# Split products side by side in the recurrence, and half-height products in the latent scores, in a two-block kernel on one core

## Chip, core and metric

The kernel runs on one core of a Trainium2 chip. Its time is the device time of the whole program in microseconds (us). Five engines work beside each other: PE (TensorE) multiplies matrices, ACT (ScalarE) and DVE (VectorE) do the elementwise work, POOL (GpSimd) here only rounds weights, SP (SyncE) issues transfers. They wait for each other by semaphores.

## What is computed

Two blocks, one after the other, on 512 tokens of 1024 features. The first holds a gated mixer and a chunked attention. The second, which the change touches, has two branches side by side: a gated recurrence over 8 heads and latent attention over 8 heads.

```python
def hgrn2_recurrence(q, k, v, log_f):
    ...
    b = jnp.cumsum(log_f, axis=3)
    q_in = q * jnp.exp(b)
    k_in = k * jnp.exp(-b)
    k_out = k * jnp.exp(b_last - b)
    scores = jnp.einsum('nbhtk,nbhsk->nbhts', q_in, k_in)
    scores = jnp.where(causal, scores, 0.0)
    o_intra = jnp.einsum('nbhts,nbhsv->nbhtv', scores, v)
    def step(state, inp):
        o_inter = jnp.einsum('bhtk,bhkv->bhtv', q_n, state)
        state = state * dec_n[..., None] + jnp.einsum('bhsk,bhsv->bhkv', k_n, v_n)
...
def mla_branch(cq, ckv, kr, mz, q_a_g, w_uq, kv_a_g, w_ukv):
        s = (jnp.einsum('bqhd,bkhd->bhqk', qn, k_nope)
             + jnp.einsum('bqhr,bkr->bhqk', qp, k_pe)).astype(jnp.float32) * scale
```

Behind the recurrence stand a root-mean-square norm of each head (`hg_norm_g`) and a gate silu(hz). Queries and keys of the latent attention have a plain part of 128 features and a rotated part of 64; the rotated key is one for all heads.

## The kernel before

**Split operands.** Every product is made of rounded parts. An operand x is written as hi + lo, and `mm3` adds hi·hi, lo·hi and hi·lo into one bank: three matmuls. ACT rounds the hi of a weight (a "cut", `whi`), POOL subtracts the lo (`wlo`), through a ring of four slots. A weight slab is 8 k-steps of three matmuls with 512 columns.

**The recurrence, a round a head.** In round r PE runs the slabs hq r, hf r, mz r-1, hz r, and between their k-steps the small work of head s = r-1: in hq the transposes of the keys (`hg_keys`) and from k = 4 the four blocks of scores (`hg_block`), in hf the square sums of head s-1 (`hg_square`) and the updates of the state (`hg_updates`, 3 products of 128 columns), in hz the outputs (`hg_outputs`, 4 products with the scores and 3 with the states, of 128 columns each, into bank 3). The order is written out by hand.

DVE runs, for each round: the lo of the squares of head r-2 (`hsqlo`), then `hg_stage` of head r-1 (`hktlo`, eight predicated copies that mask the scores out of the banks into `hs`, `hslo`, the states `hst`, then the norm and the gate of head r-2, `hstlo`), then `hg_project` of head r (running sums, decays, products, and the lo parts, of which `hqxlo` lets PE begin the blocks of scores and `hqblo` is the last). ACT runs beside it: the square of head r-2 from bank 3 (`ho`) and its rounding, a cut, silu of hz and mz (`hz`, `mzg`, behind a table load), `hkthi`, a cut, `hshi` (behind the masks), and so on down to the exponentials of `hg_project` and the hi parts. Both engines take their instructions strictly in this order. The last block of scores also waits for `mzg`.

**The passage.** After head 7 the six slabs dn project the latent inputs. ACT squares five of them into `dsq`, DVE adds them, PE sums over features (`tok`, in the first four k-steps of slab g0 0). DVE turns the rotated key (`turn`, four `cross`, `sum`, written to `mt`), and makes diagonals (`ddiag`) of the inverse roots, which PE spreads over the rows (`wide`). ACT rounds the turned key (`kp`), cuts, and then makes the gate `mcg`, for which PE's slab pa 0 waits.

**The latent scores** (`ml_scores`). For each head and each of four tiles of 128 queries PE adds three matmuls of the plain part and two of the rotated part: `mqp` with the hi and with the lo of the key `mkp`. `mqp` holds on 64 rows the hi, on the other 64 the lo of the rotated query; `mkp` holds the key twice. The widths are 128, 256, 384 and 512 keys.

Of the kernel before, what the change touches and what calls it, by code (L numbers as in the profile page):

```python
# [28 lines left out]
P = 128  # L29
# [17 lines left out]
DN_BANK = (1, 0, 2, 5, 4)  # L47
# [95 lines left out]
def build(nc, xt, w, vecs, ws, bs, relx, fins, consts, masks_hg, masks_ml, xs, rel_tab, tk, out):  # L143
    ctx = ExitStack()
    with ctx:
# [77 lines left out]
        with ExitStack() as scope:  # L223
# [18 lines left out]
            hqbs = [sb(n, [P, 2, TT - 1, P], F32R, scope) for n in ("hqbhi", "hqblo")]  # L242
# [4 lines left out]
            hss = [sb(n, [P, S], F32R, scope) for n in ("hshi", "hslo")]  # L247
# [11 lines left out]
        hv = [u[:, 0:KT, :].rearrange("p h (t v) -> p h t v", v=P) for u in (yhi, ylo)]  # L259
        with ExitStack() as scope:  # L260
# [126 lines left out]
        dnV = steps("dn_dve", ["q1", "q2", "k1"] + ["turn", "cross0", "cross1", "mean", "inv", "cross2", "cross3", "sum", "diag", "kplo"]  # L387
# [6 lines left out]
        mrA = steps("mr_act", ["hi0", "hi1"], MH // 2)  # L394
# [3 lines left out]
        msP = steps("ms_pe", ["s"], MH)  # L398
# [105 lines left out]
        def _(pe):  # L504
# [8 lines left out]
            def slab(name, i, dst, rhs, first=True, last=True, between=None, tiles=None, offset=0, heads=None,  # L513
# [3 lines left out]
                for k in ks:  # L517
# [5 lines left out]
                    b = [t[:, k, :] for t in rhs]  # L523
# [272 lines left out]
            def hg_block(s, t):  # L796
                if t == 0:
                    pe.wait_ge(hpV.sem, hpV.at("qlo", s))
                    if s >= 1:
                        pe.wait_ge(htV.sem, htV.at("far1", s - 1))  # L800
                if t == 2 and s >= 1:
                    pe.wait_ge(mzA.sem, mzA.at("z", s - 1))
                keys = [u[:, t * P:(t + 1) * P] for u in hkos]
                if t < TT - 1:
                    return mm3(bank[5 + t][:, 0:CROSS + P], keys, [u[:, t, HC:] for u in hqxs], True, True)
                mm3(bank[5][:, CROSS + P:S], keys, [u[:, t, HC:HX] for u in hqxs], True, True)
                return mm3(bank[6][:, CROSS + P:CROSS + 2 * P], keys, [u[:, t, HX:] for u in hqxs], True, True)
# [32 lines left out]
            def hg_outputs(s, k):  # L840
                if k % 2 == 0:
                    return
                t = k // 2
                cols = slice(t * P, (t + 1) * P)
# [4 lines left out]
                last = mm3(bank[3][:, cols], [u[:, s, t, :] for u in hv], [u[:, cols] for u in hss], True, t == 0)  # L849
# [1474 lines left out]
```

## Time and profile before

| what | us |
|---|---|
| device time, median of 3 runs | 1290.8 (1290.31 to 1291.3) |
| the profiled execution, device time | 1290.74 |
| its span | 1288.9 |
| PE busy | 1279.2 |
| DVE, ACT, POOL busy | 726.0, 689.4, 498.9 |
| granted clock of TensorE over the span | 0.999 |

A timeline has one line for an instruction: start and duration in us, engine, line, operation, out<-in with sizes, count, and in brackets the idle time just before it and what ended that. PE's matmuls overlap, since each is pipelined: what one costs is the distance to the next start. The same holds, by a little, for DVE and ACT. Names of tiles without their number: mcg is the gate's tile, wide the spread roots.

### The profile page before, as it was taken

How to read it: one execution, taken by the hardware profiler on the slowest of the kernel's cores; microseconds unless marked ns; L12 is line 12 of the kernel's file. 1: busy time of each engine (PE TensorE's matmuls, PEld its weight loads, DVE VectorE, ACT ScalarE, POOL GpSimd, SP SyncE). 2: the span in 40 equal slices, each digit the busy share in tenths (PEclk: the TensorE clock that was granted, in tenths of full speed). 3: DMA queues.
4: the chain of work that ended last, by engine and by line, in shares of the span. 5: the costliest groups of instructions: out<-in, count | busy, mean ns of one | idle time of the engine just before them, and what ended most of it. 6: DMA issues, size and time to landing. Idle time of an engine off the chain costs nothing.

```text
span 1288.9 us, 16219 instructions
## 1 busy us (share of the span) xinstructions
PE 1279.2 (99%) x6297; PEld 1073.6 (83%) x6297; DVE 726.0 (56%) x1321; ACT 689.4 (53%) x1031; POOL 498.9 (39%) x207
## 2 busy tenths in 40 slices
PE   9999999999999999999999999999999999999998
PEld 7888888888887888888888888888878888888886
DVE  6656556552138456565768377777656556642442
ACT  5535544543235657666447577777655545462422
POOL 4553433434444332322335534434333333334530
PEclk9999999999999999999999999999999999999999
DMA  5732332324332232332243322222223222225411
GB/s 176 274 119 95 91 98 86 103 87 164 98 101 95 86 105 69 98 97 65 66 160 99 115 82 66 82 82 66 82 82 101 72 88 74 91 99 204 163 57 66
DMA packets 42589, 132.32 MB, mean 103 GB/s; under 512 B 6992, under 2 KB 9744, under 8 KB 42000
## 3 DMA queue, kind: packets, MB, share of 16 engines
q1 hardware_dynamic: 36416, 115.36, 28.0%
q10 hardware_dynamic: 6096, 15.92, 3.5%
q8 instruction: 50, 0.82, 0.3%
q14 instruction: 27, 0.22, 0.1%
HBM read 124.97 MB, written 10.49 MB: 105 GB/s over the span
## 4 chain that ended last, share of the span: by engine, by line
PE 93%; DVE 4%; ACT 1%; DMA 1%; issue 1%; POOL 0%; SPq 0%; DVEq 0%; ACTq 0%
PE banks L509 28%; PE banks L511 28%; PE banks L510 28%; PE banks L716 2%; PE banks L708 1%; PE banks L697 1%; DVE ylo L1748 1%; DMA raw<-w 1%; PE banks L623 1%; PE banks L936 1%; DVE nfull L1744 1%; ACT whi L1097 0%; PE banks L968 0%; PE banks L967 0%; DVE acc L1612 0%
## 5 line engine op out<-in xcount | busy, mean ns | idle before, releaser
L499 POOL TENSOR_TENSOR wlo<-raw,whi 128x1024 fp32r<-128x1024 f32 (+2 forms) x198 | 487.9, 2466 | 718.2 <-ACT whi L1097 717.8
L509 PE MATMUL banks<-hhi,whi 128*128 128x512 f32 x736 | 292.9, 398 | 0.2 <-DVE hlo L1795 0.2
L511 PE MATMUL banks<-hlo,whi 128*128 128x512 f32 x736 | 287.2, 390 | 0.0
L510 PE MATMUL banks<-hhi,wlo 128*128 128x512 f32 x736 | 287.1, 390 | 0.0
L1097 ACT ACTIVATE whi<-raw 128x1024 fp32r<-128x1024 f32 (+2 forms) x198 | 205.3, 1038 | 148.8 <-PE banks L511 86.7
L509 PE MATMUL banks<-yhi,whi 128*128 128x512 f32 x464 | 182.8, 394 | 0.7 <-ACT mcg L1471 0.5
L511 PE MATMUL banks<-ylo,whi 128*128 128x512 f32 x464 | 180.9, 390 | 0.0
L510 PE MATMUL banks<-yhi,wlo 128*128 128x512 f32 x464 | 180.7, 389 | 0.0
L511 PEld LDWEIGHTS banks<-hlo,whi 128*128 128x128 f32 x736 | 138.2, 188 | 29.3
L509 PEld LDWEIGHTS banks<-hhi,whi 128*128 128x128 f32 x736 | 138.5, 188 | 25.4 <-DVE hlo L1795 1.0
L510 PEld LDWEIGHTS banks<-hhi,wlo 128*128 128x128 f32 x736 | 138.6, 188 | 24.5
L509 PEld LDWEIGHTS banks<-yhi,whi 128*128 128x128 f32 x464 | 87.1, 188 | 22.7 <-issue 3.0
L511 PEld LDWEIGHTS banks<-ylo,whi 128*128 128x128 f32 x464 | 87.1, 188 | 18.5
L510 PEld LDWEIGHTS banks<-yhi,wlo 128*128 128x128 f32 x464 | 87.2, 188 | 17.8
L509 PE MATMUL banks<-whi,yhi 128*128 128x512 f32 x192 | 76.3, 397 | 0.5 <-POOL wlo L499 0.5
L511 PE MATMUL banks<-wlo,yhi 128*128 128x512 f32 x192 | 74.8, 389 | 0.0
L510 PE MATMUL banks<-whi,ylo 128*128 128x512 f32 x192 | 74.7, 389 | 0.0
L1236 ACT ACTIVATE sc<-sc,sm 128x128 f32<-128x128 f32 (+1 forms) x64 | 35.1, 550 | 26.3 <-DVE sm L1809 26.3
L1704 DVE TENSOR_TENSOR mt<-mt,sz 128x512 f32<-128x512 f32 x16 | 26.3, 1641 | 37.8 <-ACT sz L1179 37.5
L509 PEld LDWEIGHTS banks<-whi,yhi 128*128 128x128 f32 x192 | 36.1, 188 | 9.1 <-issue 0.8
L510 PEld LDWEIGHTS banks<-whi,ylo 128*128 128x128 f32 x192 | 36.1, 188 | 7.6 <-issue 0.5
L511 PEld LDWEIGHTS banks<-wlo,yhi 128*128 128x128 f32 x192 | 36.0, 188 | 7.6
(389 smaller groups left out, 2177.4 us busy)
## 6 DMA issues: line engine op xcount, KB each, us to landing
raw<-w SPq DMA_DIRECT2D x193, 512.0 KB, 3.5
rel_tab<-relx ACTq DMA_DIRECT2D x1, 4096.0 KB, 19.5
tab<-rel_tab SPq DMA_DIRECT2D x16, 224.0 KB, 3.5
x<-xt ACTq DMA_DIRECT2D x1, 2048.0 KB, 8.7
x_kept<-x ACTq DMA_DIRECT2D x1, 2048.0 KB, 7.4
parts_kept<-mcg SPq DMA_DIRECT2D x8, 256.0 KB, 4.3
mgt<-parts_kept SPq DMA_DIRECT2D x8, 256.0 KB, 3.7
x<-x_kept ACTq DMA_DIRECT2D x1, 2048.0 KB, 8.3
```

The costliest lines, as they stand in the source:

```text
L499: nc.gpsimd.tensor_tensor(lo[:, begin:width], raw[:, n % 2, begin:width], f32(hi[:, begin:width]), ALU.subtract).then_inc(lo_done, 1)
L509: nc.tensor.matmul(dst, a[0], b[0], start=first, stop=False)
L510: nc.tensor.matmul(dst, a[1], b[0], start=False, stop=False)
L511: return nc.tensor.matmul(dst, a[0], b[1], start=False, stop=last)
L623: nc.tensor.matmul(mixes[q][:, t, :, :], vhi[:, t, cols], wts[:, q, :, :], start=True, stop=False)
L697: done = nc.tensor.matmul(banks[:, c:c + QW[t]], a[rows, t * P:(t + 1) * P], b[rows, 0:QW[t]], start=first, stop=last)
L708: last = nc.tensor.transpose(banks[:, c:c + P], sc[:, q, of:of + P], ident)
L716: last = nc.tensor.matmul(bank[AO[i][q]][:, k * P:S], av[q][:, i, k, :], p[:, q, AK[q][k]:AK[q][k] + KW[k]], start=k == 0 and p is phi, st ...
L936: last = nc.tensor.transpose(bank[b][:, c:c + P], msc[:, QO[t] + k * P:QO[t] + (k + 1) * P], ident)
L1097: nc.scalar.activation(parts(slab)[0][:, begin:width], raw[:, n % 2, begin:width], ACT.Copy).then_inc(hi_done, 1)
L1236: e = nc.scalar.activation(row, row, ACT.Exp, bias=sm[:, q, 1, t:t + 1], accum_out=sm[:, q, 2, t:t + 1])
L1704: V.tensor_tensor(mt[:, q, :], mt[:, q, :], sz[:, q, :], ALU.mult).then_inc(uzV.did(f"y{q}"), 1)
```

## The change

In the recurrence the hi and lo parts of the moving operand now lie side by side in one tile (`hv`, `hss`, `hqbs`), 256 columns, so that one matmul with the hi of the other side makes two halves, and a second one adds lo·hi into the first half. The halves are added afterwards: for the states by three new adds on DVE, for the outputs by `hg_low` (ACT copies the second half to `hb`) and `hg_sum` (DVE adds the first); square and norm read `hb` in place of the bank. The outputs use banks 3 and 5, so the blocks of scores stand in another order and block 0 waits for the sum; some dn slabs have other banks. In the passage the sums over features move from g0 into dn 5, and DVE's order changes. In the latent scores the product with the lo of the key is made on the 64 rows of the query's hi alone for the tiles 3, 2 and 1, at the end of the head, with tile 3 on one half of the rows and 2 and 1 on the other; ACT writes a second copy of the hi (`mqd`) for that.

```diff
 def hg_scores(r, k):
+                if k == 4:
+                    pe.wait_ge(hpV.sem, hpV.at("qlo", s))
+                    if s >= 1:
+                        pe.wait_ge(htV.sem, htV.at("far1", s - 1))
+                    hg_block(s, 1)
+                if k == 5:
+                    hg_block(s, 3, slice(CROSS, CROSS + P))
+                if k == 6:
+                    if s >= 1:
+                        pe.wait_ge(hoV.sem, hoV.at("sum", s - 1))
+                    hg_block(s, 0)
+                if k == 7:
+                    hg_block(s, 3, slice(0, CROSS))
+                    if s >= 1:
+                        pe.wait_ge(mzA.sem, mzA.at("z", s - 1))
+                    hg_block(s, 2).then_inc(htP.did("scores"), 1)
...
 def hg_updates(s, k):
-                last = mm3(bank[4][:, t * P:(t + 1) * P], [u[:, t, :] for u in hkts], [u[:, s, t, :] for u in hv], True,
-                           True)
+                values = hv[s // TT][:, s % TT, t, :, :]
+                nc.tensor.matmul(update_pairs[t], hkts[0][:, t, :], values, start=True, stop=False)
+                last = nc.tensor.matmul(update_pairs[t][:, 0:P], hkts[1][:, t, :], values[:, 0, :], start=False, stop=True)
...
 def hg_outputs(s, k):
+                    pe.wait_ge(htV.sem, htV.at("st3", s))
                     if s >= 1:
-                        pe.wait_ge(hoV.sem, hoV.at("norm", s - 1))
+                        pe.wait_ge(hoV.sem, hoV.at("sum", s - 1))
+                nc.tensor.matmul(to, values[:, 0, :], hss[:, t, :, :], start=True, stop=False)
+                last = nc.tensor.matmul(to[:, 0:P], values[:, 1, :], hss[:, t, 0, :], start=False, stop=t == 0)
...
+                    nc.tensor.matmul(to, hsts[0][:, t - 1, :], hqbs[:, s % 2, t - 1, :, :], start=False, stop=False)
+                    last = nc.tensor.matmul(to[:, 0:P], hsts[1][:, t - 1, :], hqbs[:, s % 2, t - 1, 0, :], start=False,
+                                            stop=True)
...
 def down_sums(k):  # now between the steps of slab dn 5
+                if k not in (2, 3, 6, 7):
+                    return
...
 def ml_scores(r):
                     nc.tensor.matmul(to, mqp[:, r % 2, cols], mkp[:, 0, keys], start=False, stop=False)
-                    last = nc.tensor.matmul(to, mqp[:, r % 2, cols], mkp[:, 1, keys], start=False, stop=True)
+                    if t == 0:
+                        nc.tensor.matmul(to, mqp[:, r % 2, cols], mkp[:, 1, keys], start=False, stop=True)
+                for t, q_part, rows in ((3, mqp[:, r % 2, :], own), (2, mqd, other), (1, mqd, other)):
+                    cols, keys, to = spots[t]
+                    last = nc.tensor.matmul(to, q_part[rows, cols], mkp[rows, 1, keys], start=False, stop=True)
...
+            def hg_low(u):
+                act.wait_ge(htP.sem, htP.at("o", u))
+                act.wait_ge(hpV.sem, hpV.at("four", min(u + 1, HH - 1)))
+                if u >= 1:
+                    act.wait_ge(hoV.sem, hoV.at("norm", u - 1))
+                for got, to in zip(out_split, hb_parts):
+                    low = nc.scalar.activation(to, got[:, :, 1, :], ACT.Copy)
...
 def hg_square(u):
-                act.wait_ge(htP.sem, htP.at("o", u))
-                nc.scalar.activation(ho[:, 0, :], bank[3], ACT.Square).then_inc(hoA.did("sq"), 1)
+                act.wait_ge(hoV.sem, hoV.at("sum", u))
+                nc.scalar.activation(ho[:, 0, :], hb[:, :], ACT.Square).then_inc(hoA.did("sq"), 1)
...
+                        twin = slice(ROPE * (1 - q), ROPE * (2 - q))
+                        nc.scalar.activation(mqd[twin, :], mt1[rows, 0, :], ACT.Copy).then_inc(mrA.did(f"twin{q}"), 1)
...
+            def hg_sum(u):
+                dve.wait_ge(hoA.sem, hoA.at("low", u))
+                for got, to in zip(out_split, hb_parts):
+                    last = V.tensor_tensor(to, got[:, :, 0, :], to, ALU.add)
...
 def hg_stage(s):
+                    dve.wait_ge(htV.sem, htV.at(f"half{n + 1}", s))
+                    V.tensor_tensor(hst[:, n, :], got[:, P:2 * P], hst[:, n, :], ALU.add).then_inc(htV.did(f"st{n + 1}"), 1)
...
 def hg_norm(u):
-                V.scalar_tensor_tensor(ho[:, 0, :], bank[3], cols("hg_g", 1)[0], ho[:, 1, :], ALU.mult,
+                V.scalar_tensor_tensor(ho[:, 0, :], hb[:, :], cols("hg_g", 1)[0], ho[:, 1, :], ALU.mult,
```

In a round of the recurrence, ACT goes from the last hi part of a projection to the keys. Before:

```order
L1403 ACTIVATE hqbhi<-hqb 128x384 [waits hp_dve]
L1325 ACTIVATE ho<-banks 128x512 [waits ht_pe,ho_dve]
L1328 ACTIVATE hsqhi<-ho 128x512 [waits hp_dve,ho_act]
L1097 ACTIVATE whi<-raw 128x1024 [waits slab_used,raw_loaded0]
L1340 ACT_TABLE_LOAD [waits ho_dve]
L1340 ACTIVATE hz<-banks 128x512 [waits slab_used]
L1344 ACTIVATE mzg<-banks 128x512 [waits slab_used]
L1350 ACTIVATE hkthi<-banks 128x384 [waits ht_pe]
L1097 ACTIVATE whi<-raw 128x1024 [waits slab_used,raw_loaded1]
L1357 ACTIVATE hshi<-hs 128x512 [waits ht_pe,ht_dve]
```

After (hb is the running sum's tile, used again for the outputs; hss holds both parts of hs):

```order
L1441 ACTIVATE hqbs<-hqb 128x3x128 [waits hp_dve]
L1355 ACTIVATE hb<-banks 128x256 [waits ho_dve,hp_dve,ht_pe]
L1355 ACTIVATE hb<-banks 128x256
L1125 ACTIVATE whi<-raw 128x1024 [waits slab_used,raw_loaded0]
L1362 ACTIVATE ho<-hb 128x512 [waits ho_dve]
L1365 ACTIVATE hsqhi<-ho 128x512 [waits hp_dve,ho_act]
L1377 ACT_TABLE_LOAD [waits ho_dve]
L1377 ACTIVATE hz<-banks 128x512 [waits slab_used]
L1381 ACTIVATE mzg<-banks 128x512 [waits slab_used]
L1387 ACTIVATE hkthi<-banks 128x384 [waits ht_pe]
L1125 ACTIVATE whi<-raw 128x1024 [waits slab_used,raw_loaded1]
L1394 ACTIVATE hss<-hs 128x4x128 [waits ht_pe,ht_dve]
```

Two copies stand ahead of the cut, and the square (ho) and its rounding now stand behind it, waiting for DVE. On DVE, the end of a projection and the begin of the next stage. Before:

```order
L2012 TENSOR_TENSOR hqxlo<-hqx,hqxhi 128x4x192 [waits hp_act]
L2015 TENSOR_TENSOR hqblo<-hqb,hqbhi 128x384 [waits hp_act]
L1912 TENSOR_TENSOR hsqlo<-ho,hsqhi 128x512 [waits ho_act]
L1929 TENSOR_TENSOR hktlo<-banks,hkthi 128x384 [waits ht_act]
L1944 COPY_PREDICATED hs<-hm,banks 128x384 [waits ht_pe]
```

After:

```order
L2067 TENSOR_TENSOR hkolo<-hd,hkohi 128x512 [waits hp_act]
L2069 TENSOR_TENSOR hqxlo<-hqx,hqxhi 128x4x192 [waits hp_act]
L1964 TENSOR_TENSOR hb<-banks,hb 128x256 [waits ho_act]
L1964 TENSOR_TENSOR hb<-banks,hb 128x256
L2074 TENSOR_TENSOR hqbs<-hqb,hqbs 128x3x128 [waits hp_act]
L1959 TENSOR_TENSOR hsqlo<-ho,hsqhi 128x512 [waits ho_act]
L1982 TENSOR_TENSOR hktlo<-banks,hkthi 128x384 [waits ht_act]
```

The two adds of the outputs' halves stand between hqxlo and the last lo part.

In the passage to the latent part, DVE from the sums of squares to the rounded key. Before (mt is the turned key, rt the sums over features, which wait for PE):

```order
L2082 TENSOR_TENSOR dsq<-dsq 128x512 [waits dn_act]
L2085 TENSOR_TENSOR mt<-banks,mm 128x512 [waits slab_used,ld_mm]
L2043 TENSOR_TENSOR mt<-banks,mm 32x512 x2
L2089 TENSOR_SCALAR rt<-banks 128x4 [waits dn_pe]
L2089 TENSOR_SCALAR rt<-banks 128x4
L2092 RECIPROCAL rt<-rt 128x8 [waits dn_dve]
L2043 TENSOR_TENSOR mt<-banks,mm 32x512 x2
L2047 TENSOR_TENSOR mt<-mt 128x512 [waits dn_dve]
L2096 TENSOR_TENSOR ddiag<-cst,rt 128x1024 [waits dn_act]
L2101 TENSOR_TENSOR mkp<-mt,mkp 128x512 [waits dn_act]
```

After:

```order
L2101 TENSOR_TENSOR dsq<-dsq 128x512 [waits dn_act]
L2152 TENSOR_SCALAR rt<-banks 128x4 [waits dn_pe,slab_used,ld_mm]
L2152 TENSOR_SCALAR rt<-banks 128x4
L2155 RECIPROCAL rt<-rt 128x8 [waits dn_dve]
L2156 TENSOR_TENSOR mt<-banks,mm 128x512
L2112 TENSOR_TENSOR mt<-banks,mm 32x512 x2
L2159 TENSOR_TENSOR ddiag<-cst,rt 128x1024 [waits dn_act]
L2112 TENSOR_TENSOR mt<-banks,mm 32x512 x2
L2116 TENSOR_TENSOR mt<-mt 128x512 [waits dn_dve]
L2166 TENSOR_TENSOR mkp<-mt,mkp 128x512 [waits dn_act]
```

The turn and all crosses now stand behind the sums, and ddiag ahead of the last two crosses.

At the end of a head's latent scores on PE, up to the next slab. Before:

```order
L509 MATMUL banks<-mk,mq 128x384
L510 MATMUL banks<-mk,mq 128x384
L511 MATMUL banks<-mk,mq 128x384
L967 MATMUL banks<-mkp,mqp 128x384
L968 MATMUL banks<-mkp,mqp 128x384
L509 MATMUL banks<-mk,mq 128x512
L510 MATMUL banks<-mk,mq 128x512
L511 MATMUL banks<-mk,mq 128x512
L967 MATMUL banks<-mkp,mqp 128x512
L968 MATMUL banks<-mkp,mqp 128x512
L509 MATMUL banks<-yhi,whi 128x512 [waits lo_done]
```

After (ylo is here the tile that holds mqd; the sizes are printed without the rows that a slice takes):

```order
L517 MATMUL banks<-mk,mq 128x384
L518 MATMUL banks<-mk,mq 128x384
L519 MATMUL banks<-mk,mq 128x384
L1002 MATMUL banks<-mkp,mqp 128x384
L517 MATMUL banks<-mk,mq 128x512
L518 MATMUL banks<-mk,mq 128x512
L519 MATMUL banks<-mk,mq 128x512
L1002 MATMUL banks<-mkp,mqp 128x512
L1007 MATMUL banks<-mkp,mqp 128x512
L1007 MATMUL banks<-mkp,ylo 128x384
L1007 MATMUL banks<-mkp,ylo 128x256
L517 MATMUL banks<-yhi,whi 128x512 [waits lo_done]
```

The products of the key's lo of the three wide tiles stand together at the end.

## Rows read from the trace of the kernel before

**Rows 1.** The page: busy us, share, instructions; a costly group of instructions.

```profile
PE 1279.2 (99%) x6297; PEld 1073.6 (83%) x6297; DVE 726.0 (56%) x1321; ACT 689.4 (53%) x1031; POOL 498.9 (39%) x207
...
L499 POOL TENSOR_TENSOR wlo<-raw,whi 128x1024 fp32r<-128x1024 f32 (+2 forms) x198 | 487.9, 2466 | 718.2 <-ACT whi L1097 717.8
```

**Rows 2.** Waits of PE, whole span: us in total, times, longest.

```profile
PE banks L988 <- DVE ddiag L2096: 1.0, 1, 1.0
...
PE banks L509 <- ACT mcg L1471: 0.5, 1, 0.5
```

**Rows 3.** Timeline of PE, slab hf: start us, duration us, operation, idle before.

```profile
838.76 0.22 PE L509 MATMUL banks<-yhi,hkthi 128*128 128x128 f32 x1
...
839.04 0.44 PE L509 MATMUL banks<-hhi,whi 128*128 128x512 f32 x1
839.32 0.40 PE L510 MATMUL banks<-hhi,wlo 128*128 128x512 f32 x1
```

**Rows 4.** Timeline of PE, first block: the 256 ones, a 128 one behind each.

```profile
203.47 0.33 PE L623 MATMUL banks<-wts,vhi 128*128 128x256 f32 x1
...
203.93 0.33 PE L623 MATMUL banks<-wts,vhi 128*128 128x256 f32 x1
```

**Rows 5.** Timeline of PE in slab hq: the start of the scores' first block.

```profile
859.59 0.31 PE L509 MATMUL banks<-hqxhi,hkohi 128*128 128x320 f32 x1
```

**Rows 6.** Timeline of ACT, same round: square, cut, table load, mzg.

```profile
857.54 0.58 ACT L1325 ACTIVATE ho<-banks 128x512 f32<-128x512 f32 x1
...
858.69 1.04 ACT L1097 ACTIVATE whi<-raw 128x1024 fp32r<-128x1024 f32 x1
859.76 1.28 ACT L1340 ACT_TABLE_LOAD   x1
...
861.54 0.59 ACT L1344 ACTIVATE mzg<-banks 128x512 f32<-128x512 f32 x1
```

**Rows 7.** Timeline of DVE, same round: end of the projection, hktlo, the masks.

```profile
858.20 0.95 DVE L2012 TENSOR_TENSOR hqxlo<-hqx,hqxhi 128x768 fp32r<-128x768 f32 x1
859.07 0.55 DVE L2015 TENSOR_TENSOR hqblo<-hqb,hqbhi 128x384 fp32r<-128x384 f32 x1
...
862.55 0.56 DVE L1929 TENSOR_TENSOR hktlo<-banks,hkthi 128x384 fp32r<-128x384 f32 x1 [2.33 <-ACT hkthi L1350]
863.86 1.98 DVE L1944 COPY_PREDICATED hs<-hm,banks 128x384 f32<-128x384 uint32 x8 [0.75 <-PE banks L511]
```

**Rows 8.** Timeline of DVE, the stage before: norm, a CAST, hstlo.

```profile
842.85 0.75 DVE L1916 SCALAR_TENSOR_TENSOR ho<-banks,vec,ho 128x512 f32<-128x512 f32 x1 [0.50 <-ACT ho L1334]
...
844.36 2.50 DVE L1923 CAST yhi<-ho 128x512 fp32r<-128x512 f32 x1
...
848.33 0.56 DVE L1960 TENSOR_TENSOR hstlo<-hst,hsthi 128x384 fp32r<-128x384 f32 x1 [0.74 <-ACT hsthi L1361]
```

**Rows 9.** Timeline of DVE in the passage: crosses, sums over features, turned sum.

```profile
959.05 1.40 DVE L2043 TENSOR_TENSOR mt<-banks,mm 32x512 f32<-32x512 f32 x2
961.62 0.23 DVE L2089 TENSOR_SCALAR rt<-banks 128x4 f32<-128x4 f32 x2 [1.17 <-PE banks L978]
...
963.57 0.69 DVE L2047 TENSOR_TENSOR mt<-mt 128x512 f32<-128x512 f32 x1
```

**Rows 10.** Timeline of PE, first block: into 64-row matmuls and out.

```profile
455.54 0.28 PE L716 MATMUL banks<-plo,hhi 128*128 128x128 f32 x1
455.75 0.38 PE L697 MATMUL banks<-khi,qhi 64*128 64x256 f32 x2
455.97 0.28 PE L697 MATMUL banks<-khi,qlo 64*128 64x256 f32 x2
...
457.54 0.40 PE L697 MATMUL banks<-klo,qhi 64*128 64x512 f32 x2
457.87 0.50 PE L509 MATMUL banks<-yhi,whi 128*128 128x512 f32 x1
458.20 0.40 PE L510 MATMUL banks<-yhi,wlo 128*128 128x512 f32 x1
```

More of the change, by code:

```diff
@@ L246, in build @@
             hs = sb("hs", [P, S], F32, scope)
[L247 removed]
+            hss = sb("hss", [P, TT, 2, P], F32R, scope)
             hst = sb("hst", [P, TT - 1, P], F32, scope)
@@ L794, in hg_keys, with hg_block @@
                 last.then_inc(htP.did("kt"), 1)
[L796 to L802, printed above, removed]
+            def hg_block(s, t, cols=slice(0, P + CROSS)):
                 keys = [u[:, t * P:(t + 1) * P] for u in hkos]
[L804 to L807, printed above, removed]
+                of, to = 5 * S + t * S, slice(HC + cols.start, HC + cols.stop)
+                if t == TT - 1:
+                    of = (5 * S if cols.start == 0 else 6 * S - CROSS) + CROSS + P
+                return mm3(banks[:, of + cols.start:of + cols.stop], keys, [u[:, t, to] for u in hqxs], True, True)
             def hg_square(u):
@@ L895, in _, with down_sums @@
             slab("dn", 2, bank[2], h, between=lambda k: hg_outputs(s, k))
-            slab("dn", 3, bank[5], h)
+            slab("dn", 3, bank[4], h)
             hg_square(s)
-            slab("dn", 4, bank[4], h)
-            pe.wait_ge(hoV.sem, hoV.at("norm", s))
-            slab("dn", 5, bank[3], h)
+            slab("dn", 4, bank[6], h)
+            def down_sums(k):
+                if k not in (2, 3, 6, 7):
+                    return
+                g, first = k // 4, 2 * (k % 2)
+                if k == 2:
+                    pe.wait_ge(hoA.sem, hoA.at("ln", s))
+                    pe.wait_ge(dnV.sem, dnV.at("q2"))
+                if k == 6:
+                    pe.wait_ge(dnV.sem, dnV.at("k1"))
+                for b in (first, first + 1):
+                    tok = nc.tensor.matmul(bank[3][:, g * TT + b:g * TT + b + 1], dsq[:, (0, QL)[g], b * P:(b + 1) * P],
+                                           ones[:, 0:1], start=True, stop=True)
+                if k == 7:
+                    tok.then_inc(dnP.did("tok"), 1)
+            slab("dn", 5, bank[5], h, between=down_sums)
             def ml_project(r):
@@ L984, in _ @@
+                last.then_inc(msP.did("s"), 1)
             pe.wait_ge(mzA.sem, mzA.all())
-            slab("g0", 0, bank[7], h, between=down_sums)
+            slab("g0", 0, bank[7], h)
             pe.wait_ge(dnV.sem, dnV.at("diag"))
-            for g, b in enumerate((6, 3)):
-                wide = nc.tensor.matmul(bank[b], ones, ddiag[:, g, :], start=True, stop=True)
-            wide.then_inc(dnP.did("wide"), 1)
+            nc.tensor.matmul(bank[3], ones, ddiag[:, 0, :], start=True, stop=True)
@@ L990, in _ @@
+            pe.wait_ge(dnV.sem, dnV.at("sum"))
+            nc.tensor.matmul(bank[5], ones, ddiag[:, 1, :], start=True, stop=True).then_inc(dnP.did("wide"), 1)
             pe.wait_ge(mcA.sem, mcA.at("gate", 0))
             pe.wait_ge(hoV.sem, hoV.all())
-            slab("pa", 0, bank[7], y_lower)
+            slab("pa", 0, bank[7], head_out)
             for r in range(MH):
@@ L1014, in _ @@
                 if r < MH - 1:
-                    slab("pa", r + 1, bank[2], y_lower)
+                    slab("pa", r + 1, bank[2], head_out)
                 else:
```

143 lines of the change are left out of this document (76 added, 67 removed).

## The prediction

> **What bounds the kernel now.** The page first [rows 1]: the matrix engine PE is busy 1279.2 of the 1288.9 us of the span, at a granted clock of 0.999 of full speed. The list of waits then says where PE stood still; the change can touch two of them, 1.0 us for ddiag and 0.5 us for mcg [rows 2]. So PE is the bound, and whatever PE no longer issues comes off the time, as long as nobody else is late. That second half is what the share of busy time does not tell, so I read the timelines of PE, ScalarE (ACT) and VectorE (DVE) over one round of the recurrence, where PE meets results of the other two once a round.
>
> **Part 1, PE work removed in the recurrence.** A product of two split operands on 128 columns was three matmuls. In [rows 3] the three begin at 838.76, and the first full one after them at 839.04 (0.28 us); that one then takes 0.28 to the next start instead of 0.23. Together 0.33 us, 0.11 a matmul, though the columns alone would ask for less: between 512-column matmuls the spacing is 0.23 (a weight slab of 24 thus takes 5.5). The new form, one matmul of 256 columns and one of 128, exists already in the first block: the two 256-column matmuls of [rows 4] start at 203.47 and 203.93, with one more between them and one of 128 behind each, so 0.23 a pair. So 0.10 saved a product. A head has 3 updates and 4 + 3 products for the outputs, 10 in all: 1.0 us a head (0.3 in the updates, 0.7 in the outputs), 8.0 us over 8 heads. This would be the gain if PE never waited.
>
> **Part 2, who is nearly late.** In a round PE starts the block of scores at 859.59 [rows 5]. It needs hqxlo, which DVE begins at 858.20 and which takes 0.95 [rows 7]: ready at 859.15. The slack is 0.44 us. DVE and ACT reach that point along a chain that contains no PE work: scores done, masks on DVE (863.86 [rows 7]), then ACT and DVE in turn up to hqxlo of the next round. The rounds repeat every 28.12 us, so from masks to the DVE instruction after hqxlo it is 28.12 - (863.86 - 859.07) = 23.33 us, and I find no wait for PE in it. Hence, however much PE saves, the round cannot fall below 28.12 - 0.44 = 27.68.
>
> **Part 3, what the change puts between hqxlo and the masks.** Before, ACT squared the outputs straight out of the bank at 857.54 [rows 6]; hktlo, which waits for ACT's hkthi, came at 862.55, and DVE still waited 0.75 for PE [rows 7]. Now the order on ACT is: two copies of the lower parts, a weight cut, then the square, which waits for the sum, and the sum stands on DVE behind hqxlo. I follow it:
> - DVE is free at 859.07. Two adds of 128x256 out of banks: hktlo with 384 columns takes 0.56 [rows 7], a cross with 512 takes 0.70 [rows 9], so 0.43 each; in a row on DVE each start comes about 0.08 before the end of the one ahead (hqxlo 0.95, next start after 0.87). Sum ready at 859.07 + 0.35 + 0.43 and the signal: 859.88. ACT's two copies of half the square's width (at most 0.58 each, from 857.54) and the cut (1.07 [rows 6]) are done by 859.8, so they hide.
> - ACT: square and its rounding took 1.15 (857.54 to 858.69 [rows 6]), now from SBUF I take 1.20: 861.08. From the table load to hktlo it is 2.79 (859.76 [rows 6] to 862.55 [rows 7]): 863.87. The masks can start 0.47 later: 864.34.
>
> That is 0.48 us later than the 863.86 of before, in which DVE waited for PE. PE itself begins its blocks right at 859.15 and would be done 0.44 before the 863.86 of old, at 863.42. But its last block (three matmuls, some 0.65 with the way to the bank, so from 862.8) waits for mzg, which starts 1.78 after the table load and takes 0.59 [rows 6]: 863.45. So PE waits a second time, 0.6 us, and is done at 864.1, just under the masks' start and 0.3 later than before. So the round becomes 28.12 + 0.48 = 28.60 us: PE would need 27.1, and DVE and ACT set the pace. From hqxlo of round 1 to that of round 7 there are 6 such loops: +2.9. Round 1 starts 0.3 earlier (its updates). After the last one PE has the late block (+0.3), then saves 0.3 and 0.7. Recurrence: -0.3 + 2.9 + 0.3 - 1.0 = **+1.9 us**.
> The three new adds of 128 columns behind hst (about 0.32 each, 1.0) come ahead of two waits of DVE, 0.50 for ACT's root and 0.74 for hsthi [rows 8]: nothing. What they cost if that cover is gone is a rival below. hss's two halves, hqbs and the copies into head_out are the same sizes as before: nothing. Every other new wait (st3 and the sum before the outputs, the sum before block 0) is met more than 1 us early.
>
> **Part 4, the passage to the latent part.** Before, tok was summed in the first four steps of g0; now in dn 5. So tok is ready 4 x 3 x 0.23 = 2.8, with one stretched matmul 2.9 us earlier. But the turn (0.7) and the first two crosses (1.4 [rows 9]), which DVE did while it waited for tok, now stand behind it, and so does ddiag before the last crosses (twice the columns of the turned sum's 0.69, about 1.2): from tok to the turned sum it was 2.64 (961.62 to 963.57 + 0.69 [rows 9]) and is now 2.64 + 0.7 + 1.4 + 1.2 = 5.9, 3.3 more. ddiag itself is early enough, and its wait of 1.0 [rows 2] goes; late next is mcg. ACT's gate stands behind the copy of the turned sum, a cut and a table load, and PE's pa 0 waits for it. 3.3 - 2.9 = **+0.4 us**, between -1 (if the sum were to hide) and +1.
>
> **Part 5, the rotated products on 64 rows.** A head loses matmuls of 512, 384 and 256 columns (0.23 + 0.175 + 0.12 = 0.525 us) and gets one of 512 on its own half, with 384 and 256 on the other half beside it: 0.29 us by the same spacings. For the price of going to half rows and back there is a nearest row: the attention's scores run so already [rows 10]. Two 64-row matmuls there start together at full pace, but going in, 0.21 pass after a 128-column matmul that allows 0.11, and the next start takes 0.22 in place of 0.12; coming out, 0.33 in place of 0.24, and then 0.33 in place of 0.23. That is 0.20 in and 0.19 out. So a head pays 0.29 + 0.39 = 0.68 for 0.525: +0.155, 8 heads **+1.3 us**; between -2.3 (no price for the switch: 0.24 alone) and +2.2 (one weight load of 0.11 more a head). The twin copies on ACT (about 0.6 each, two in every second head) run while PE works on a slab of g0 (5.5) and the values ahead of the scores: hidden.
>
> The Trainium skill, TensorEngine Tiling (Array Packing), Key Properties, says that a change of tiling mode drains the engine: the four stretched starts of [rows 10] agree. The same page, Theoretical Speedup, gives up to 2x for a contraction of 64; by that alone a head would gain 0.26 and eight 2.1 us, a rival below.
>
> **Sum.** 1.9 + 0.4 + 1.3 = +3.6 us on a span of 1288.9, in an execution of 1290.74 whose runs have the median 1290.8: **1294.4 us**.
>
> **Rivals.**
> *The square's chain does not bind* (0.20). If the sum comes out earlier than I have it, or part of ACT's stretch runs ahead, the floor is the 27.68 of part 2. Recurrence: -0.3 - 6 x 0.44 - 1.0 - 0.4 = -4.4; with parts 4 and 5: -2.7, 1288.1. It decides where the chain after hqxlo is 0.5 us shorter than worked out. Against it: each step is an instruction of known length behind its predecessor on its own engine. This is the faster end. The full -8.0 needs both the 0.44 and the chain to be wrong: 0.03, 1284.5.
> *The halves come nearly free* (0.10). Part 5 gives -2.3 instead of +1.3: 1290.8. For it stands only the 2x; against it [rows 10].
> *GpSimd holds DVE up* (0.12). A CAST of 512 columns takes 2.50 us [rows 8] where 0.6 would do: it starts beside one of GpSimd's wlo, 2.47 each [rows 1]. In the new order the weight cut moves ahead of the square, so a wlo starts at about 859.4, in the middle of the sum, and norm reads hb from SBUF. If the adds, which read a bank, are held like the CAST only 0.3 us a round, that is 6 x 0.3 = 1.8 more, 1296.2; if the whole second add waits for the end of the wlo, 2 us a round, 1306. hktlo and the masks, which read banks too, keep their pace, so I give the large case 0.03 of the 0.12.
> *As forecast* (0.55): 1292.5 to 1296.5, from 0.25 us either way a round and half the bounds of part 5.
>
> **How the numbers follow.** About 0.2% (2.6 us) is what a measurement tells from no change: below 1288.2 is faster, above 1293.4 slower. Of the forecast 0.42 lies above, 0.13 within; the third rival is slower as a whole. The first is split at 1288.1, 0.12 to 0.08; the full gain is faster, the free halves lie within: rounded, faster 0.15, same 0.30, slower 0.55. The range 1287.5 to 1297.0 leaves out the full gain, a part of the first rival and the large case of the third.
>
> **What the profile after would show.** Right: rounds of 28.6 us; two waits of PE a round, 1.5 together, about 0.9 for hqxlo and 0.6 for mzg; DVE never waiting for PE before the masks; hktlo going straight on into them. In the passage no wait for ddiag, one of about 2 us for mcg. In a head's rotated products 0.68 us between the last full-row start and pa's resumed pace. Rounds of 27.7 with only the first wait would prove the first rival, of 27.1 without waits the full gain. The forecast fails above all if the sum on DVE takes its place before hqxlo's end by some other route, or if the table load before hz overlaps with waiting.

## The result, and the profile after

The changed kernel takes 1297.1 us (median of 5 runs, 1295.46 to 1297.95); against the kernel before, run beside it, the ratio is 1.0048, 95% interval 1.0036 to 1.0059. That is slower, as forecast, but by 6.3 us (6.2 by the ratio) instead of 3.6, and on the upper edge of the range, which ended at 1297.0. The profiled execution, the slowest of the five, took 1297.95 us with a span of 1296.2, 7.3 more than before.

The page: PE's instructions are fewer and its busy time falls by 1.5 us against [rows 1], while the span grows.

```profile
PE 1277.7 (99%) x6217; PEld 1063.1 (82%) x6217; DVE 750.0 (58%) x1361; ACT 698.3 (54%) x1055; POOL 497.0 (38%) x207
```

PE's list of waits (who waited for whom, us in total, times, longest):

```profile
PE banks L517 <- ACT mzg L1381: 4.0, 7, 0.6
PE banks L517 <- DVE hqxlo L2069: 2.6, 6, 0.5
PE banks L517 <- ACT mcg L1517: 2.4, 1, 2.4
...
PE banks L517 <- POOL wlo L507: 0.7, 1, 0.7
PE banks L517 <- DVE mcg L2126: 0.4, 1, 0.4
```

Of [rows 2], the wait for ddiag is gone and that for mcg has grown from 0.5 to 2.4. New are two waits a round of the recurrence. I take the places in turn.

**A round.** DVE in the round of [rows 7], with the masks of the round before as first line:

```profile
837.26 1.97 DVE L1997 COPY_PREDICATED hs<-hm,banks 128x384 f32<-128x384 uint32 x8
...
859.65 0.95 DVE L2069 TENSOR_TENSOR hqxlo<-hqx,hqxhi 128x768 fp32r<-128x768 f32 x1
860.51 0.75 DVE L1964 TENSOR_TENSOR hb<-banks,hb 128x256 f32<-128x256 f32 x2
861.18 2.28 DVE L2074 TENSOR_TENSOR hqbs<-hqb,hqbs 128x384 fp32r<-128x384 f32 x1
...
865.47 0.56 DVE L1982 TENSOR_TENSOR hktlo<-banks,hkthi 128x384 fp32r<-128x384 f32 x1 [1.40 <-ACT hkthi L1387]
865.94 1.96 DVE L1997 COPY_PREDICATED hs<-hm,banks 128x384 f32<-128x384 uint32 x8
```

The masks start at 837.26 and 865.94, 28.68 apart (28.12 before), and DVE has no wait ahead of them. Between hqxlo and the masks stand the two adds (hb), the lo parts hqbs, hsqlo and hktlo, and a wait of 1.40 for ACT. What ACT does meanwhile (compare [rows 6]):

```profile
858.99 0.64 ACT L1355 ACTIVATE hb<-banks 128x256 f32<-128x256 f32 x2
...
861.36 0.63 ACT L1362 ACTIVATE ho<-hb 128x512 f32<-128x512 f32 x1 [0.79 <-DVE hb L1964]
...
862.67 1.28 ACT L1377 ACT_TABLE_LOAD   x1
...
864.46 0.59 ACT L1381 ACTIVATE mzg<-banks 128x512 f32<-128x512 f32 x1
864.93 0.50 ACT L1387 ACTIVATE hkthi<-banks 128x384 fp32r<-128x384 f32 x1
```

ACT copies the low part, cuts, waits for DVE's sum, squares and rounds, and only then come the table load, hz, mzg and hkthi. PE stands still twice, for hqxlo and for mzg (compare [rows 5]):

```profile
860.65 0.41 PE L517 MATMUL banks<-hqxhi,hkohi 128*128 128x320 f32 x1 [0.45 <-DVE hqxlo L2069]
...
865.10 0.42 PE L517 MATMUL banks<-hqxhi,hkohi 128*128 128x320 f32 x1 [0.58 <-ACT mzg L1381]
```

**What PE saves** is there all the same. The update that stood in [rows 3]:

```profile
840.18 0.28 PE L848 MATMUL banks<-ylo,hkthi 128*128 128x256 f32 x1
840.30 0.22 PE L849 MATMUL banks<-ylo,hktlo 128*128 128x128 f32 x1
840.36 0.45 PE L517 MATMUL banks<-hhi,whi 128*128 128x512 f32 x1
840.64 0.39 PE L518 MATMUL banks<-hhi,wlo 128*128 128x512 f32 x1
```

From the start of the pair to that of the second full matmul it is 0.46, before 0.56: 0.10 saved, as worked out.

**The passage.** Windows of the span (length, busy us and count of PE, weight loads, DVE, ACT, POOL, then granted clock, DMA share, GB/s):

```profile
965.00:970.00 5.00, 3.36 (x12) 1.77 (x10) 2.68 (x4) 2.88 (x4) 1.26 (x1) 1.00 0.09 34
970.00:975.00 5.00, 4.28 (x12) 3.37 (x13) 3.77 (x6) 3.53 (x6) 1.09 (x1) 0.66 0.33 105
975.00:978.00 3.00, 3.00 (x15) 2.48 (x14) 2.80 (x5) 1.78 (x3) 0.23 (x1) 1.00 0.00 0
```

In the middle one the granted clock is 0.66. Windows of 1 us show 1.00 up to 971, 0.61 from 971 to 972, 0.50 from 972 to 974, 0.69 to 975, then 1.00 again: half of full speed is the 1.2 GHz level. It is the slab that follows the wait for mcg:

```profile
970.72 0.50 PE L517 MATMUL banks<-yhi,whi 128*128 128x512 f32 x1 [2.36 <-ACT mcg L1517]
...
972.19 0.63 PE L518 MATMUL banks<-yhi,wlo 128*128 128x512 f32 x1
972.61 0.63 PE L519 MATMUL banks<-yhi,whi 128*128 128x512 f32 x1
...
975.39 0.39 PE L518 MATMUL banks<-ylo,wlo 128*128 128x512 f32 x1
975.62 0.39 PE L519 MATMUL banks<-ylo,whi 128*128 128x512 f32 x1
```

**A head's scores.** The end of the first head's:

```profile
994.26 0.40 PE L1002 MATMUL banks<-mkp,mqp 128*128 128x512 f32 x1
994.59 0.50 PE L1007 MATMUL banks<-mkp,mqp 64*128 64x512 f32 x1
994.59 0.55 PE L1007 MATMUL banks<-mkp,ylo 64*128 64x384 f32 x2
995.07 0.50 PE L517 MATMUL banks<-yhi,whi 128*128 128x512 f32 x1
995.41 0.40 PE L518 MATMUL banks<-yhi,wlo 128*128 128x512 f32 x1
```

The two halves start together. From the last full-row start ahead of the halves to the second one behind them, 994.26 to 995.41, it is 1.15; less two full spacings of 0.23 that makes 0.69. Forecast was 0.68. Two heads together take 46.55 us (20.83 + 25.72 between first rotated products) against 46.23 before: +0.16 a head.

**The first head loses more.** Here the distance to the second head's products grows from 20.64 to 21.41 us, and the list above has a wait of PE of 0.4 for DVE's product with the gate (mcg L2126), 0.6 with the restart. Several steps lie between the twin copies and that wait (ylo is the tile of the twins, msm holds the scores' row maxima):

```profile
987.26 0.63 ACT L1561 ACTIVATE ylo<-mt 64x512 fp32r<-64x512 f32 x1
989.23 0.74 ACT L1125 ACTIVATE whi<-raw 128x640 fp32r<-128x640 f32 x1
...
990.04 3.93 POOL L507 TENSOR_TENSOR wlo<-raw,whi 128x640 fp32r<-128x640 f32 x2 [5.77 <-ACT whi L1125]
...
995.21 1.06 ACT L1125 ACTIVATE whi<-raw 128x1024 fp32r<-128x1024 f32 x1 [2.10 <-DMA raw<-w]
...
996.95 1.83 DVE L2215 TENSOR_SCALAR msm<-msm 128x4 f32<-128x4 f32 x1
...
1002.54 0.68 DVE L2126 TENSOR_TENSOR mcg<-banks,mcg 128x512 f32<-128x512 f32 x1
```

Each twin takes 0.63, so the cut behind them is late, and with it GpSimd's wlo, the transfer into the buffer that this wlo frees, and the next cut, which waits 2.10 for that transfer (1.01 in experiment 2, without twins). The wlo of that cut runs from 996.35 to 998.75 and lies over a step of DVE on four columns, which takes 1.83 here and 0.17 in all later heads. In the six profiles with twin copies this step takes 1.75 to 1.92 and PE waits 0.3 to 0.5 for the product; in the six without them it takes 0.18 to 1.18 and PE does not wait. No run takes the twins alone away, so this chain is read from the traces and not tested by itself.

**The account of the 7.3 us,** followed along PE. The changed profile enters the second block 0.46 earlier (623.29 against 623.75): before had waited 0.50 for a wlo at 30.11, in the first block, which the change does not touch. hqxlo of round 1 starts another 0.3 earlier, the six longer rounds add 3.3, the late block of scores in the last one 0.55, and the cheaper products behind it give 0.9 back: the last matmul of slab g0 0 starts 2.2 later (966.24 against 964.06). The wait for mcg makes that 2.8 at the start of pa 0. Then half clock 1.6, eight heads 1.3, the first head's 0.6, and a wait of 0.7 for a wlo at 1210.96, with its restart 0.9: together 7.2. The 0.46 and the 0.9 are not the change's: a wait for a wlo stands at 30 us in seven of the twelve profiles, and at 1211 in this one alone. Without the two the change costs 6.7.

### The profile page after: what moved, and what is told of

It reads as the page before. It is cut to its first block, busy times and chain, and to the rows that moved or that the text cites. A ratio compares the mean times of both kernels' runs of the same rounds, so it can differ in the third digit from the quotient of the medians.

```text
span 1296.2 us, 16131 instructions
## 1 busy us (share of the span) xinstructions
PE 1277.7 (99%) x6217; PEld 1063.1 (82%) x6217; DVE 750.0 (58%) x1361; ACT 698.3 (54%) x1055; POOL 497.0 (38%) x207
## 4 chain that ended last, share of the span: by engine, by line
PE 75%; DVE 12%; ACT 8%; issue 2%; DMA 1%; POOL 1%; SPq 0%; ACTq 0%; DVEq 0%
PE banks L517 23%; PE banks L519 22%; PE banks L518 22%; PE banks L724 2%; DVE hd L2030 1%; PE banks L716 1%; PE banks L705 1%; DMA raw<-w 1%; ACT whi L1125 1%; DVE ylo L1796 1%; DVE hs L1997 1%; PE banks L631 1%; ACT L1377 1%; ACT L1416 1%; ACT L1415 1%
## 5 line engine op out<-in xcount | busy, mean ns | idle before, releaser
L517 PE MATMUL banks<-yhi,whi 128*128 128x512 f32 x432 | 171.6, 397 | 2.5 <-ACT mcg L1517 2.4
L518 PE MATMUL banks<-yhi,wlo 128*128 128x512 f32 x432 | 168.8, 391 | 0.0
L519 PE MATMUL banks<-ylo,whi 128*128 128x512 f32 x432 | 168.4, 390 | 0.0
L517 PEld LDWEIGHTS banks<-yhi,whi 128*128 128x128 f32 x432 | 81.5, 189 | 24.5 <-issue 4.3
L519 PEld LDWEIGHTS banks<-ylo,whi 128*128 128x128 f32 x432 | 81.1, 188 | 17.2
L518 PEld LDWEIGHTS banks<-yhi,wlo 128*128 128x128 f32 x432 | 81.6, 189 | 16.3
L1768 DVE TENSOR_TENSOR x<-x,banks 128x512 f32<-128x512 f32 x8 | 5.5, 688 | 63.6 <-PE banks L519 54.8
```

Source lines behind the costliest of these rows:

```text
L517: nc.tensor.matmul(dst, a[0], b[0], start=first, stop=False)
L518: nc.tensor.matmul(dst, a[1], b[0], start=False, stop=False)
L519: return nc.tensor.matmul(dst, a[0], b[1], start=False, stop=last)
```

## The experiments

**1. The square out of the loop.** Is the new chain behind hqxlo what sets the round?

```diff
 # ACT, round r
                 cut()
-                if u >= 0:
-                    hg_square(u)
                 if s >= 0:
                     hg_silu_z(s)
                 if r >= 2:
                     ml_silu_z(r - 2)
                 if s >= 0:
                     hg_keys(s)
+                    if u >= 0:
+                        hg_square(u)
 # DVE, hg_stage(s), behind hktlo
+                if s >= 1:
+                    hg_square(s - 1)
 # DVE, the loop over the rounds
-                if r >= 2:
-                    hg_square(r - 2)
```

> The changed kernel with two steps moved in each round: on ACT the square of the summed outputs and its rounding stand behind hkthi instead of ahead of the table load; on DVE hsqlo stands between hktlo and the masks. Nothing is left out. Theory A (the chain sum - square - rounding - table load - hz - mzg - hkthi - hktlo paces the round): the load starts about 2.1 us earlier, PE's wait for mzg (4.0 us in 7 waits) vanishes, the wait for hqxlo stays or grows, and the round falls from 28.69 to the 27.7 that hqxlo allows, at most 27.9 with hsqlo now ahead of the masks: 6 x 0.8 to 6 x 1.0 us, 1291.1 to 1292.3. Theory B (the two adds on DVE, or DVE held up beside GpSimd, pace it): the round stays at 28.69, 1297.1.

Measured 1292.2 us (11 runs, ratio to before 1.0006, 0.9997 to 1.0015). The wait for mzg is gone, the one for hqxlo is 3.1 us in 6, and the round is 27.93. Theory A holds. Why the round is not 27.7, from DVE and ACT in it:

```profile
858.31 2.29 DVE L2076 TENSOR_TENSOR hqbs<-hqb,hqbs 128x384 fp32r<-128x384 f32 x1
860.52 0.55 DVE L1982 TENSOR_TENSOR hktlo<-banks,hkthi 128x384 fp32r<-128x384 f32 x1
861.70 0.69 DVE L1959 TENSOR_TENSOR hsqlo<-ho,hsqhi 128x512 fp32r<-128x512 f32 x1 [0.62 <-ACT hsqhi L1365]
862.31 1.86 DVE L1999 COPY_PREDICATED hs<-hm,banks 128x384 f32<-128x384 uint32 x7
...
859.99 0.50 ACT L1387 ACTIVATE hkthi<-banks 128x384 fp32r<-128x384 f32 x1
861.03 0.63 ACT L1365 ACTIVATE hsqhi<-ho 128x512 fp32r<-128x512 f32 x1
```

hsqlo waits 0.62 for the rounded square (hsqhi), and the masks start behind it, about 0.14 after PE's last score (which starts at 861.82 and takes 0.31). Another 0.10 is PE's first matmul after the wait for hqxlo, 0.25 to the next start instead of 0.15. 27.68 + 0.14 + 0.10 is 27.92. hqbs with its 384 columns takes 2.29 where 0.55 would do [rows 7], beside one of GpSimd's wlo, but it costs nothing: hktlo, at 860.52, needs hkthi, which is done at 860.49.

**2 and 3. The halves taken out, and the halves alone.**

```diff
 # 2: the changed kernel, ml_scores
-                    if t == 0:
-                        nc.tensor.matmul(to, mqp[:, r % 2, cols], mkp[:, 1, keys], start=False, stop=True)
-                for t, q_part, rows in ((3, mqp[:, r % 2, :], own), (2, mqd, other), (1, mqd, other)):
...
+                    last = nc.tensor.matmul(to, mqp[:, r % 2, cols], mkp[:, 1, keys], start=False, stop=True)
 # 3: the same, the other way round, in the kernel before, with the twin copies
```

> The changed kernel with the rotated products of the latent scores on all 128 rows again, as before; recurrence and passage stay as changed. Nothing is left out. Theory A (going to half rows and back costs 0.39 a head, against 0.24 of columns saved): 8 x 0.155 = 1.2 us faster, 1295.9. Theory B (the halves give what the columns say, 0.24 a head): 1.9 us slower, 1299.0.

> The kernel before with only the rotated products on 64 rows each, with the twin copies on ACT. Nothing is left out. Theory A: 8 x 0.155 = 1.2 us slower than before, 1292.0. Theory B (the halves save their columns): 1.9 us faster, 1288.9. Either way no wait in the passage and the clock at full speed there.

Measured: without the halves 1294.2 us (ratio 1.0026, 1.0017 to 1.0034), 2.9 less than the changed kernel (2.8 by the ratios); the halves alone 1292.8 (ratio 1.0010, 1.0002 to 1.0019), 1.8 more than the 1291.05 of before beside them by the medians and 1.3 by the ratio. The sign is A's in both; the size, with these intervals, is not settled by the times. In the profile of 3 the steady heads again cost 0.16 each, 1.3 in all, and the first head 0.6 more, which I had not counted: 1.9. The 2.9 in 2 is 1.0 more than that; no run explains the rest, which is less than the 2.5 us by which the five runs of the changed kernel differ.

**4. The place of the switch's price.** All three half-height products on the same half, one behind the other, no twin copies, in the kernel before (the edit is shown against experiment 3):

```diff
-                for t, q_part, rows in ((3, mqp[:, r % 2, :], own), (2, mqd, other), (1, mqd, other)):
+                for t, q_part, rows in ((3, mqp[:, r % 2, :], own), (2, mqp[:, r % 2, :], own), (1, mqp[:, r % 2, :], own)):
```

> The kernel before with the lo products of tiles 3, 2 and 1 at the end of the head on 64 rows, but all three on the same half, one after the other, and without twin copies on ACT. Nothing is left out. Theory A (the price is that of going to half rows and back, 0.39 a head): no columns are saved, so 8 x 0.39 = 3.1 us slower than before, 1294.2. Theory B (the price lies in two halves working at once, or in the twin copies): within 0.5 us of before, 1291.

Measured 1293.8 us (ratio 1.0023, 1.0013 to 1.0033), 3.2 more than before. PE in the first head:

```profile
990.02 0.40 PE L970 MATMUL banks<-mkp,mqp 128*128 128x512 f32 x1
990.35 0.80 PE L975 MATMUL banks<-mkp,mqp 64*128 64x512 f32 x3
991.08 0.50 PE L509 MATMUL banks<-yhi,whi 128*128 128x512 f32 x1
991.42 0.40 PE L510 MATMUL banks<-yhi,wlo 128*128 128x512 f32 x1
```

Two heads take 21.07 + 25.97 = 47.04 us, +0.41 a head; the first head has no extra, so going to half rows does not bring it. So half rows cost 0.4 a visit with nothing beside one another, and side by side give back 0.24 of it. That price is the switch's, not that of two halves working at once. [rows 10] had it at 0.39.

**5. PE kept at work during its wait.** Two more copies of the last spreading matmul (same operands, same result) ahead of pa 0:

```diff
             pe.wait_ge(dnV.sem, dnV.at("sum"))
+            nc.tensor.matmul(bank[5], ones, ddiag[:, 1, :], start=True, stop=True)
+            nc.tensor.matmul(bank[5], ones, ddiag[:, 1, :], start=True, stop=True)
             nc.tensor.matmul(bank[5], ones, ddiag[:, 1, :], start=True, stop=True).then_inc(dnP.did("wide"), 1)
```

> The changed kernel with two more copies of the second matmul that spreads the roots (same operands, same result, 0.86 us each) ahead of slab pa 0, so that PE works during most of its wait of 2.4 us for mcg. Nothing is left out. Theory A (the TensorE clock falls because PE stands still there for 2.4 us, and costs 1.55 us in slab pa 0): the granted clock stays at full speed, pa 0 takes 5.6 in place of 7.2 us, the gate comes no later, and the time falls by 1.5 us, to 1295.6. Theory B (the clock falls for another reason, for instance a pause of that length somewhere else): pa 0 stays at 7.2 us and the time at 1297.1 or a little above.

Measured 1295.9 us (ratio 1.0033, 1.0020 to 1.0045), 1.2 less than the changed kernel by the medians and 1.9 by the ratios; its span is 2.1 shorter (1.6 in the slab; the wait near 1211 is gone as well, and the first block is 0.4 longer). The window that holds the slab (the wait is now 0.6):

```profile
971.00:976.00 5.00, 4.86 (x21) 4.04 (x22) 4.35 (x7) 3.25 (x7) 0.51 (x1) 1.00 0.28 105
```

The clock stays at 1.00 and from the second matmul on the starts are 0.23 apart; the slab takes 5.6 again (971.14 to 976.72), though the gate comes no earlier (970.40). Work that computes nothing new makes the kernel faster: A holds. In the profiles of experiments 1, 2 and 10, where the wait of 2.4 stands, the clock falls behind it as in the changed kernel (5 us windows of 0.66, 0.71 and 0.66).

**6. The wait itself taken away.** On ACT the gate ahead of the turned key:

```diff
             nc.scalar.activation(rt3[:, 2, :, :], rt3[:, 1, :, :], ACT.Sqrt).then_inc(dnA.did("root"), 1)
+            gate0(0)
             act.wait_ge(dnV.sem, dnV.at("sum"))
             nc.scalar.activation(mkp[:, 0, :], mt1[:, 0, :], ACT.Copy).then_inc(dnA.did("kp"), 1)
             cut()
...
-            gate0(0)
```

> The changed kernel with one step moved in the passage: on ACT the gate mcg of slab g0 0 stands right behind the root, ahead of the rounding of the turned key and of the cut. Nothing is left out. Theory A (pa 0 waits 2.4 us only because the gate stands behind the turned sum, the rounding, the cut and the table load, and the clock falls because of that wait): the wait shrinks below 0.6 us, the clock stays at full speed in pa 0, and the time falls by 2.0 + 1.6 = 3.6 us, to 1293.5. Theory B (another result becomes late, the latent inputs' lo parts for instance, or the clock falls anyway): at most 2 us are won, 1295 or above.

Measured 1293.0 us (ratio 1.0018, 1.0009 to 1.0027), 4.1 less than the changed kernel (3.9 by the ratios). ACT, and the window of the slab:

```profile
966.35 0.69 ACT L1513 ACTIVATE mcg<-banks,vec 128x512 f32<-128x512 f32 x1 [2.90 <-PE banks L519]
```

```profile
967.00:972.00 5.00, 5.00 (x22) 3.76 (x21) 3.62 (x5) 3.75 (x7) 2.41 (x1) 1.00 0.00 1
```

mcg starts as soon as the slab g0 0 is done, PE does not wait for it, and the clock stays up: A holds.

**7. All three together.** Late square, full rows, gate first:

> The changed kernel with the late square, the rotated products on all rows and the gate ahead of the turned key together. Nothing is left out. Theory A (three separate costs that add): from 1292.2 with the late square alone, 1.9 us less for the full rows and 3.6 less for the gate, 1286.7, below the kernel before. Theory B (they hide one another: the rounds' gain is given back in the passage): 1289 or above.

Measured 1285.7 us (5 runs, 1285.33 to 1285.91; ratio 0.9961, 0.9948 to 0.9973): below the kernel before. Alone the three edits gave 4.9, 2.9 and 4.1 us, together 11.9, and here 11.4: the costs add.

**8. One table load less as well.** The kernel of experiment 7, with Ln and Exp of the root behind one table load. What holds hqxlo back?

```diff
 # ACT, hg_root
+                act.preload_act_table_set("natural_log_exp_and_others")
                 act.wait_ge(hoP.sem, hoP.at("ms", u))
                 nc.scalar.activation(ho[:, 1, :], sum_bank(u), ACT.Ln, bias=eps, scale=1.0 / P)...
```

> As the run before, and ACT loads the table that has both functions of the root (Ln and Exp) at once, in place of two loads of 1.28 us a round. Nothing is left out. Theory A (with the square out of the way it is ACT, from hshi over the root to hsthi, that makes hqxlo late, so that PE still waits 0.5 us a round): the round falls from 27.93 towards the 27.1 that PE needs, by 0.5 to 0.8 us, 1282 to 1284. Theory B (DVE itself, with its CAST beside GpSimd, holds hqxlo): no change against the run before, 1286.7.

Measured 1283.1 us (1282.77 to 1283.75; ratio 0.9941, 0.9929 to 0.9954). ACT in a round, Ln and Exp of the root behind one load:

```profile
836.08 1.28 ACT L1357 ACT_TABLE_LOAD   x1
837.37 0.69 ACT L1359 ACTIVATE ho<-banks,cst 128x512 f32<-128x512 f32 x1
838.09 0.63 ACT L1361 ACTIVATE ho<-ho 128x512 f32<-128x512 f32 x1
```

The round is 27.54. The list of waits has no hqxlo any more, but PE's starts still show a gap:

```profile
855.42 0.40 PE L518 MATMUL banks<-hlo,whi 128*128 128x512 f32 x1
855.95 0.42 PE L516 MATMUL banks<-hqxhi,hkohi 128*128 128x320 f32 x1
```

0.53 instead of 0.23, and the next start comes after 0.25 instead of 0.15, so PE itself needs 27.54 - 0.40 = 27.14; I had 27.1. The Trainium skill, ScalarE: Activation LUTs, Table sets, says that Ln and Exp lie together in one set and need one load. The trace of this run agrees, with one load ahead of both; left to itself the kernel made two of 1.28 us, which the traces of both kernels show.

**9 and 10. The same load taken out of the kernel before, and of the changed one.**

> The kernel before, with the one table load of 1.28 us a round taken out (Ln and Exp of the root from one table), nothing else. Nothing is left out. Theory A (PE bounds the kernel before, and ACT's chain ends 0.44 us ahead of it): no change, 1290.6, rounds of 28.12. Theory B (the load was in the way there too, and the gain of the run with all four edits is the load's own): 1287 or below.

> The changed kernel with only that table load taken out. Nothing is left out. Theory A (one loop of DVE and ACT paces the changed kernel, so that a piece taken out ahead of hqxlo counts as one behind it): the round falls by the 0.39 us that it fell by in the kernel with the late square (27.93 to 27.54), to 28.30, and the time by 6 x 0.39 = 2.3 us, to 1294.8. Theory B (what stands behind hqxlo paces the round alone): rounds of 28.69, 1297.1.

Measured: before without the load 1290.9 us against 1290.8 beside it (ratio 1.0000, 0.9990 to 1.0009), rounds of 28.12 to the hundredth. Changed without the load 1295.0 (ratio 1.0030, 1.0019 to 1.0041), rounds of 28.38 where I had said 28.30. So the kernel before was held by PE, and the changed one by a loop of DVE and ACT, in which a piece ahead of hqxlo counts too. It counts only in part: of the 1.28 us of the load 0.31 comes off the round, because ACT's next cut then waits 0.86 for PE, which it does not in the changed kernel, and the loop runs through PE. The gain of experiment 8 over before is not the load's own.

## Why the prediction was right, and where it was not

- **Part 1** (0.10 a product, 1.0 a head): right. 0.46 against 0.56 in the update, and PE's need of 27.14 a round in experiment 8 against 28.12 means 1.0 saved.
- **Part 2** (a floor near 27.7 set by DVE and ACT ahead of hqxlo): right in size: with the square away the round was 27.93, and removing a load ahead of hqxlo lowered it. One sentence was wrong: DVE does wait for PE in that stretch, for the updates (1.85 us in the trace before). It cost nothing before, since DVE waits for ACT's root right behind it, 0.50 [rows 8]. That part 3 put the three new adds at nothing came out by a hair: in the changed kernel they fill this cover, the norm starts at 844.36 and the root is done at 844.32.
- **Part 3** (rounds of 28.60): the mechanism was right, each step nearly so: hqxlo's start to the sum's signal 1.71 (forecast 1.68), square and rounding 1.31 (1.20), table load to hktlo 2.80 (2.79), to the masks 0.47. The mis-sized term is the square from SBUF: 0.1 a round, 0.4 to 0.5 us in six. The late block of the last round cost 0.55 instead of 0.3. Both waits of PE came at the named places; their list shows 0.45 and 0.58, with the restarts 0.7 and 0.85 in the starts, as against 0.9 and 0.6. Their sum of 1.55 is the forecast's 1.5.
- **Part 4** (+0.4, a wait of about 2 us for mcg): the wait came, 2.4 us, through the chain described: from the sums to the start of the turned sum it is 5.2 us, before 1.95. From the last matmul of g0 0 to pa 0 it is 4.48 against 3.87, +0.6 and not +0.4, since tok came 2.6 earlier against g0 and not 2.9. The step that failed is what I took the wait to cost. I counted it as late time alone and did not ask what a standing PE does to the clock; that was 1.6 us, shown by experiments 5 and 6, the largest part of the miss.
- **Part 5** (+0.155 a head): right at 0.16. What failed is "hidden" for the twin copies. It holds in every pair of heads but the first, where they shift a wlo onto a step of DVE: 0.6 us.
- **The rivals.** The unbound chain (27.7 a round) is nearly what experiment 1 makes of the kernel, not what the change does. The halves are not free. GpSimd does hold DVE up, but at hqbs, 2.28 us, which lies beside ACT's chain and costs nothing in the changed kernel or in experiment 1; where it costs is the first head's scores, which no rival named.
- **In sum** 3.6 was forecast; 0.4 (rounds), 0.25 (late block), 0.2 (passage), 1.6 (clock) and 0.6 (first head) more make about 6.7, as in the account of the profile. The medians say 6.3, within what the five runs differ by. Every miss went the same way, so that the range still held the result owes something to luck: its upper end was meant for sizes of the named terms, and not for a term of 1.6 that the sum lacked.

## What to carry to other kernels

Where the bounding engine meets two others once a round, its savings are worth only the slack of their loop, and an edit that adds steps to that loop is paid in full every round: so move the steps that nobody waits for (here the square) behind those that somebody does. A step can be put ahead of a long table load or behind it; that choice was worth 0.75 us a round here. And a new wait of the matrix engine costs more than its length once it is long enough for the clock to fall; look at the granted clock in the windows behind it.

## What I had not expected of the hardware

- After 2.36 us of standing still PE ran at 1.2 GHz from about 971 to 974.5, 1.6 us lost in one slab of 5.6; after 0.64 us (experiment 5) it did not. In [rows 2] before had waited 1.0 and 0.5 there, with the spreading matmuls between, and the granted clock stayed at 1.00.
- Going to 64 rows and back costs 0.41 us a visit even with nothing gained by it; a visit must replace clearly more than that. Here the three products had 0.525 us of columns in all, so the most that side by side could win was 0.24.
- An SBUF-to-SBUF subtraction of 384 columns on DVE (hqbs) took 2.28 us beside GpSimd's wlo, while adds that read a bank kept to 0.38 each. A step on four columns took 1.83 us in the same way, and that was enough to make PE wait.
